# Head 1's first keys scaled before head 0's combine, head 2's key weights split before head 0's output, and own_t's product moved into head 1

## The diff under test

Three steps of the DVE program move; no instruction is added or taken away, and no other engine's program is touched.

- `k_scale(1, 0)` stands ahead of `combine(0)` instead of behind it.
- At head 0, `split_for("attend", 0)` now reaches one unit further, which is unit 14: its split stands ahead of `head_out(0)`. It stood behind it, in `split_for("scores", 1, 0, ahead=1)`.
- The product of own_t with the norm factor (line 1975) leaves head 0, where it stood ahead of `head_out(0)`, and stands in head 1, between its second `bias_scores` (with the splits behind it) and `combine(1)`.

```diff
                 bias_scores(h, 1)
+                if h == 0:
+                    k_scale(1, 0, ahead=0)
+                if h == 1:
+                    dve.wait_ge(own_t, 1)
+                    V.tensor_tensor(XR[:], XR[:], XRSTD[:, S - XW:S].unsqueeze(1).broadcast_to([P, KT, XW]),
+                                    ALU.mult).then_inc(own_t, 1)
                 combine(h)
-                k_scale(h + 1, 0)
+                if h:
+                    k_scale(h + 1, 0)
                 if h == HEADS - 2:
                     mem_low(V, dve, 0)
                 k_low(h + 1, 0)
...
                 k_low(h + 1, 1)
                 if h == 0:
-                    split_for("attend", 0, ahead=0)
-                    dve.wait_ge(own_t, 1)
-                    V.tensor_tensor(XR[:], XR[:], XRSTD[:, S - XW:S].unsqueeze(1).broadcast_to([P, KT, XW]),
-                                    ALU.mult).then_inc(own_t, 1)
+                    split_for("attend", 0, ahead=1)
                 head_out(h, ahead=None if h else 0)
```

## The computation

```python
xn = rmsnorm(h, norm_mix_g[l]);  proj = xn @ w_in[l]      # u, q, k, v
s = einsum('bqhmd,bkhmd->bhmqk', q, k) * scale + bias;  s = where(allowed, s, NEG_INF)
p = softmax(s);  a = p[:, :, 0] - lam * p[:, :, 1]
o = rmsnorm(einsum('bhqk,bkhe->bqhe', a, v), subln_g) * (1 - lambda_init)
y_a = multiscale_pool(u, w_pool_group[l], pool_scale[l]) @ w_a_proj[l];  y_b = o @ w_b_proj[l]
g_a, g_b = split(sigmoid(xn @ w_gate[l] + b_gate[l]))
h = h + (g_a * y_a + g_b * y_b) @ w_out[l]
```

## Where the time went without the edit

| what | value |
| --- | --- |
| timed runs, slowest core | 513.21 us (513.05 to 513.59) |
| profiled execution, its own time | 515.71 us |
| its span on the slowest core | 513.9 us |
| spans of cores 0 to 3 | 513.9, 508.4, 513.1, 509.8 us |
| spans of cores 4 to 7 | 511.3, 507.0, 513.6, 507.7 us |
| mean granted PE clock of the cores | 0.989 to 0.996 |
| busy: PE, DVE, ACT, POOL | 95%, 71%, 55%, 17% |

### Its profile

How to read it: one execution, slowest core, us unless ns; L and a number is a source line. 1 busy time by engine, 2 the same in 40 slices (tenths; PEclk the granted TensorE clock), 3 DMA queues, 4 the chain that set the end, 5 groups by cost and what they waited for, 6 DMA issues and landing times.

```text
span 513.9 us, 7248 instructions; the slowest of 8 cores (507.0 to 513.9 us)
## 1 busy us (share of the span) xinstructions
PE 488.8 (95%) x2810; PEld 424.1 (83%) x2810; DVE 364.1 (71%) x457; ACT 282.1 (55%) x407; POOL 86.7 (17%) x65
## 2 busy tenths in 40 slices
PE   0999997999999999999999999999999999999994
PEld 0879886799988998889989998789788878888883
DVE  2669897684267535673069999989786589987992
ACT  3560553241333113652255798676777479998671
POOL 0303524043140611431024100000100000000110
PEclk9999999799999999999999999999999999999998
DMA  7985609341165513374049999999999799999961
GB/s 209 299 257 139 145 16 245 92 154 42 44 202 139 189 43 68 138 207 162 1 107 319 271 305 304 286 319 297 346 264 332 215 336 317 296 317 293 316 246 41
DMA packets 64340, 106.88 MB, mean 208 GB/s; under 512 B 3337, under 2 KB 25226, under 8 KB 64050
## 3 DMA queue, kind: packets, MB, share of 16 engines
q1 hardware_dynamic: 62866, 103.98, 67.0%
q10 hardware_dynamic: 1440, 2.45, 1.3%
HBM read 103.75 MB, written 2.66 MB: 207 GB/s over the span
## 4 chain that ended last, share of the span: by engine, by line
PE 71%; DVE 13%; issue 6%; DMA 5%; ACT 3%; POOL 1%; SPq 0%; POOLq 0%; DVEq 0%; ACTq 0%
PE bank L912 19%; PE bank L914 18%; PE bank L913 18%; DVE w_lo L1701 8%; PE transpose_banks L937 3%; DMA w_raw<-in_w_cq 3%; DMA x_t<-in_x_keys_t 3%; PE bank L998 2%; PE score_banks L912 1%; PE score_banks L982 1%; PE score_banks L914 1%; PE score_banks L913 1%; PE score_banks L983 1%; PE transpose_banks L913 1%; PE transpose_banks L912 1%
## 5 line engine op out<-in xcount | busy, mean ns | idle before, releaser
L1701 DVE TENSOR_TENSOR w_lo<-w_raw,w_hi 128x1024 fp32r<-128x1024 f32 x168 | 205.6, 1267 | 3.5 <-ACT w_hi L1338 2.2
L1338 ACT ACTIVATE w_hi<-w_raw 128x1024 fp32r<-128x1024 f32 x128 | 128.7, 1053 | 20.6 <-DMA w_raw<-in_w_ff 6.3
L912 PE MATMUL bank<-w_hi,x_t_hi 128*128 128x256 f32 (+1 forms) x256 | 76.9, 300 | 0.0
L914 PE MATMUL bank<-w_hi,x_t_lo 128*128 128x256 f32 (+1 forms) x256 | 75.9, 296 | 0.0
L913 PE MATMUL bank<-w_lo,x_t_hi 128*128 128x256 f32 (+1 forms) x256 | 75.8, 296 | 0.0
L912 PE MATMUL bank<-x_t_hi,w_hi 128*128 128x512 f32 x128 | 53.1, 415 | 16.1 <-DVE x_t_lo L1757 12.9
L834 POOL TENSOR_SCALAR w_hi<-w_raw 128x1024 fp32r<-128x1024 f32 x36 | 46.0, 1285 | 115.6 <-PE bank L914 95.6
L1833 DVE CUSTOM_DVE_ANT_0 scores<-score_banks,bias_tile 128x1024 f32<-128x1024 f32 x16 | 19.6, 1224 | 53.1 <-PE score_banks L983 52.6
L914 PE MATMUL bank<-x_t_hi,w_lo 128*128 128x512 f32 x128 | 51.8, 405 | 0.0
L913 PE MATMUL bank<-x_t_lo,w_hi 128*128 128x512 f32 x128 | 51.8, 405 | 0.0
L912 PEld LDWEIGHTS bank<-w_hi,x_t_hi 128*128 128x128 f32 x256 | 49.1, 192 | 1.5 <-DVE w_lo L1872 0.2
(11 more groups left out here) (225 smaller groups left out, 982.1 us busy)
## 6 DMA issues: line engine op xcount, KB each, us to landing
w_raw<-in_w_ff SPq DMA_DIRECT2D x64, 512.0 KB, 12.2
w_raw<-in_w_in SPq DMA_DIRECT2D x31, 512.0 KB, 9.4
w_raw<-in_w_gate SPq DMA_DIRECT2D x16, 512.0 KB, 9.0
w_raw<-in_w_ckv SPq DMA_DIRECT2D x16, 512.0 KB, 12.4
x_t<-in_x_keys_t SPq DMA_DIRECT2D x8, 512.0 KB, 13.8
bias_tile<-row_scratch SPq DMA_DIRECT2D x8, 512.0 KB, 5.5
w_raw<-in_w_b_proj SPq DMA_DIRECT2D x8, 512.0 KB, 12.4
w_raw<-in_w_a_proj SPq DMA_DIRECT2D x8, 512.0 KB, 14.6
```

The source lines that it names most:

```text
L912: mm(acc, ah, bh, start=start, stop=False)
L914: return mm(acc, al, bh, start=False, stop=stop)
L1338: A(WH[slot][:], WR[RAW[high][0]][:], ACT.Copy).then_inc(w_hi_act, 1)
L1701: V.tensor_tensor(WL[slot][:], WR[RAW[split][0]][:], WH[slot][:].bitcast(F32), ALU.subtract).then_inc(w_lo, 1)
```

## Forecast, written ahead of the run

PE, busy 95% of the span, was taken as the bound, losing time where it waits for DVE. Core 6 would win 3.3 us and set the end; the span's 3.6 us took 513.21 to 509.6 us, range 508.3 to 512.2.

## Measured

Change in run time: -0.89%.

The ratio of the changed kernel's time to the time before is 0.9911 (95% interval 0.9897 to 0.9924). On 513.21 us that is 508.6 us (507.9 to 509.3), 4.6 us less. The forecast was 509.6 us, with a range of 508.3 to 512.2. The ratio is taken from the three of six executions of the changed kernel in which all cores kept a mean clock of 0.995 or more; in the other three, of 527.7 to 530.1 us, two cores lay at 0.93 to 0.94. The profiled execution took 509.13 us, with a span of 507.3 us on the slowest core.

The account below looks back on a forecast made before the run.

Parts of the forecast that it names:

- The place and its price: Around head 1's scores and keys, PE waits and a lower clock lose 6.2 us on core 0, 4.4 on core 6.
- V: Follow-ups' measure: time from head 0's first scores to head 1's transposes, 29.35 us before, averaged over cores.
- Early keys: Head 1's first keys scaled before combine(0): last keys ready about 1.05 us earlier, PE's 0.42 us wait gone.
- Unit 14 ahead of head_out(0): Its split ends at 86.3, before PE wants it at 86.8: the 2.90 us wait and lower clock go.
- The product: Moved before combine(1), taking 1.36 us: new PE wait at head 1's transposes, 0.4 to 1.2 us core 0, 1.1 core 6.
- W: Time from head 1's first scores to the transposes of its probabilities; forecast 10.5 to 11.3 us on all cores.
- The rule on the port: A two-SBUF-input DVE instruction and a GpSimd SBUF read exclude each other; product takes 1.36 us with POOL idle.
- The sum: Core 6: 4.4 us removed, 1.1 paid, 3.3 won; it sets the end at 510.3, span 3.6 us shorter.
- Less to win in the timed runs: Slowest timed core waits without the clock drop, so only 2.1 us is won: 511.1 us; chance 0.24.
- The wait comes back as combine(1): POOL copies across the moved product: PE waits 1.2 us or more, clock falls, 2.5 us added: 512.5 us; chance 0.11.
- Slower through the fill of cross-attention: The w_cq transfer near 344 lands later for cores entering that stage earlier, PE waits: 515.5 us; chance 0.06.
- Nothing: Unit 14's split still ends after 89, so PE starts as late as now: 513.2 us; chance 0.06.

Follow-up runs that it names:

- u_split: The changed kernel with unit 14's split back behind head_out(0); ratio 0.9934 to the kernel before.
- a_full: The changed kernel with all three moves, measured again on another occasion beside follow-up kernels; ratio 0.9907 to the kernel before.
- u_product: The changed kernel with own_t's product left in head 0, behind unit 14's split; ratio 0.9912 to the kernel before.
- s_split: The kernel before with only unit 14's split moved, ahead of own_t's product and head_out(0); ratio 0.9938.
- u_keys: The changed kernel without the early keys, k_scale(1, 0) behind combine(0) as before; ratio 0.9937 to the kernel before.
- s_keys: The kernel before with only head 1's first keys scaled ahead of combine(0); ratio 0.9966.
- d_one: The changed kernel with one more value-preserving DVE pass over own_t behind the product in head 1; ratio 0.9959 to the kernel before.
- d_three: The changed kernel with three more value-preserving DVE passes over own_t behind the product in head 1; ratio 1.0047 to the kernel before.

## Review

### Why the prediction was right, and where it was short

- **The place and its price.** Right. The cost of 6.2 us on core 0 and 4.4 on core 6, the lower clock included, was there to be won: V fell by 5.65 and 4.37 us on these cores, with what is paid at the transposes already taken off.
- **Early keys.** Right in the trace: k_scale(1, 0) in the gap, ACT's copies in time, the 1.26 us ahead of k_low(1, 0) gone. Head 1's last keys were ready 1.5 us earlier, counted from head 0's first scores (15.72 us before, 14.20 after, on core 0), where 1.05 was forecast. *Mis-sized:* "PE's 0.42 us goes, and not more". From head 0's first scores to head 1's it was 15.98 us on all cores and is 15.30, so 0.68 us went. The profile's idle time counts from the modelled end of the matmul before. In the changed kernel attend(0) ends at 82.86 + 1.95 = 84.81 on core 0, and the scores start at 84.56, 0.25 us ahead of that end; so the wait cost that much more than its printed number.
- **Unit 14 ahead of head_out(0).** Right: no wait of PE on it is printed, and the clock is 1.00 on all cores; from start to start core 3 loses 0.24 us there and core 6 0.14. The cover was thin as said: the split took 1.37 to 2.10 us on six cores, behind a POOL instruction that had started first, and 1.23 on the other two, and on core 0 it ended at 85.33, 0.24 us ahead of PE's start at 85.57. u_split shows 0.81 to 0.99 us for the missing move.
- **The product.** Right at 1.36 us (1.34 to 1.35), and the wait came where it was put. *Mis-sized:* 0.4 us, and 1.1 on core 6. W is 0.16 to 0.93 us above the floor of 10.07, and 0.31 on core 6, of which 0.14 is unit 14's; so five cores lie below the 10.5 to 11.3 us that were forecast for W on all of them. On the four cores without a printed wait the transposes start 0.39 us after the matmul before, where 0.23 is the unbroken step: 0.16 us is paid there too. On core 6 POOL's copy of unit 17 came at 86.07 us, long before the split of unit 16, and not across it. On cores 0 and 7 it did lie across it (the split took 1.88 and 1.98 us), and these two pay most; on cores 2 and 4 only its end did (1.38 and 1.40 us). POOL's copy waits for the transfer of its weights, so which core pays hangs on when a transfer lands, and it differs between executions: in a_full cores 1, 3, 5 and 6 wait there.
- **The rule on the port** (the Trainium skill, page "SBUF — State Buffer", section "Who interferes with whom") agrees with these rows: the product takes 1.35 us beside an idle POOL and 2.19 us across a copy (u_product), the split 1.22 and 2.11 (s_split, core 1).
- **The sum: the step that failed.** "Core 6 then sets the end" at 510.3, by 412.5 us behind the transposes and a payment of 1.1. For core 6 the terms missed by 0.26 us (the keys) and 0.8 us (the payment), 1.07 together: 4.37 won in V, 3.3 forecast. And its last stretch was not its own: of the 412.5 us, PE waited 0.61 us at 345.26 and 0.34 at 360.64 in the cross-attention stage, which the forecast carried over. In the changed kernel it has neither wait, and all eight cores need 410.7 to 410.9 us. Such waits turn up on single cores in other runs (a_full, core 3: 1.16 us at 339.65, shown below), so they seem to belong to an execution and not to a core. The same holds for the moment of arrival. Core 2, at 513.1 us and with 14.11 us of W as long as core 6, was left out of the sum, and it is the longest now. To pick one core of one profile as the one that sets the end was the mistake; the mean over cores (-3.6) and the gain of the cores that lose the clock (4.4 to 6.2 less the payment) were the two numbers to lay between.
- **Some luck.** In the profiled executions the longest span fell by 6.6 us (513.9 to 507.3), where the sum had 3.6. The timed runs, which were 2.5 us shorter than the profiled one to begin with, had less to lose and won 4.6. That the sum was too small for the profiled execution, and was then carried over whole, brought the forecast closer to the time than its terms were.
- **Less to win in the timed runs** (0.24) falls as a forecast: it put the time at 511.1. The step from the profiled to the timed runs did shrink the gain, by 2.0 us. Its condition, a clock that does not fall in them, is not traced; the mean clocks of 0.989 to 0.993 on most of the longest cores speak against it.
- **The wait comes back as combine(1)** (0.11) falls: POOL has no copy across the product in its new place, which takes 1.34 to 1.35 us on all cores.
- **Slower through the fill of cross-attention** falls: the last stretch got shorter, not longer. **Nothing** falls with u_keys, u_split and u_product, which all are faster than before.

PE's line in a_full on core 3, the wait in that stage (that core needs 412.4 us from the transposes on):

```profile
339.65 0.47 PE L912 MATMUL bank<-w_hi,act_t_hi 128*128 128x512 f32 x1 [1.16 <-DVE w_lo L1701]
```

What sets that wait was not tried.

### What to carry to other kernels

Where an in-order engine feeds a busy PE, measure a loss from the start of one PE step to the start of a later one, on all cores, and not from the printed waits, which leave out both the lower clock behind them and a part of their own length. Moves that shorten the same delay from different sides do not add up, so each is worth testing without the others: here two of the three gave all that could be measured. And in a kernel whose cores run apart, forecast the slowest core from the spread of all of them, as the core that is slowest in one profile is so partly by its arrival and by waits that the next execution puts elsewhere.

### What the runs showed of the hardware

- After PE waits of 1.24 to 1.80 us the granted clock stayed at 1.00 (before, s_keys, d_one); after waits of 1.99, 2.00, 2.08, 2.09, 2.16, 2.21, 2.73 and 2.90 us (before, s_keys, d_one) and of 4.30 to 4.88 us (d_three) it fell to the level of 1.2 GHz, and after one of 2.09 us (core 3 before) it stayed. With this same printed wait of 2.09 us W was 12.41 us on core 3, where the clock stayed, and 14.07 on core 6, where it fell. So a saving of some tenths of a us can be worth a whole clock fall.
- An idle time of 0.42 to 0.45 us in the profile cost 0.66 to 0.69 us from start to start, on all eight cores.
- A split or the product that starts just behind a POOL copy can take 0.6 to 0.9 us longer: the split of unit 16 took 1.88 us instead of 1.22 behind a copy that had started 0.24 us earlier.
